# GpSimd instead of VectorE makes the four sums of weight blocks of each set in the first token group

### Which function is being tuned?

```python
def _trunk_layer(x, w_in, ...):
    proj = x @ w_in                      # (2080, 1024) @ (1024, 6152)
    x_a, gate_b, gate_c, z_a, q, k, v, f_logit, z_b, merge = jnp.split(proj, ...)
    u = gate_c * x_a                     # short causal convolution over u
    y_a = gate_b * conv * jax.nn.silu(z_a)
    att = _fox_attention(q, k, v, ...)   # forgetting attention, 8 heads of 64
    y_b = att * jax.nn.silu(z_b)
    g = jax.nn.sigmoid(merge)
    mixed = g_a * (y_a @ w_proj_a) + g_b * (y_b @ w_proj_b)
    y = _layer_norm(ALPHA * x + mixed @ w_out, ln_g, ln_b)
```

### Which lines change?

`sums_w` and `sum_w4` are issued on GpSimd instead of VectorE. Operations, operands, semaphores and waits are the same. On VectorE 96 instructions go. On GpSimd they stand in a loop over the 24 sets, behind the six `add_shift` of the start: four sums of set i, then `inverse_std` of the block of rows that is normalised in iteration i, if there is one. The `inverse_std` of blocks 12 to 17 follow behind the loop as before. PE's and ACT's programs are unchanged.

```diff
-            def sums_w(i):
-                dve.wait_ge(raw_in[i % 2], 32 * (i // 2) + 32)
-                dve.wait_ge(*lo_ready(i, 0))
-                dve.tensor_tensor(operand(i, 3), operand(i, 0), operand(i, 4), ALU.subtract).then_inc(w_sum, 1)
...
@@ VectorE, start
-            sums_w(0)
             low_x(0, 4)
@@ VectorE, iteration i
-                    sum_w4(0)
...
-                if more and made(i + 1, 1):
-                    sums_w(i + 1)
...
-                if more and made(i + 1, 6):
-                    sum_w4(i + 1)
@@ GpSimd
+            def sums_w(i):
+                pool.wait_ge(raw_in[i % 2], 32 * (i // 2) + 32)
+                pool.wait_ge(*lo_ready(i, 0))
+                pool.tensor_tensor(operand(i, 3), operand(i, 0), operand(i, 4), ALU.subtract).then_inc(w_sum, 1)
+                pool.tensor_tensor(operand(i, 4), operand(i, 4), operand(i, 5), ALU.add).then_inc(w_sum, 1)
+                if i:
+                    pool.wait_ge(*lo_ready(i - 1, 1))
+                pool.wait_ge(w_sum, 4 * i + 1)
+                pool.tensor_tensor(operand(i, 1), operand(i, 5), operand(i, 3), ALU.subtract).then_inc(w_sum, 1)
+
+            def sum_w4(i):
+                pool.wait_ge(*lo_ready(i, 2))
+                pool.wait_ge(w_sum, 4 * i + 3)
+                pool.tensor_tensor(operand(i, 6), operand(i, 2), operand(i, 1), ALU.subtract).then_inc(w_sum, 1)
...
-            for n in range(NBLK, NG * NBLK):
+            for i in range(PER):
+                sums_w(i)
+                sum_w4(i)
+                n = norm_at(i, 0)
+                if n is not None:
+                    inverse_std(n)
+            for n in range(2 * NBLK, NG * NBLK):
                 inverse_std(n)
```

### Where does the old version spend its time?

How to read it: one execution, slowest core, us unless ns; L and a number is a source line. 1 busy time by engine, 2 the same in 40 slices (tenths; PEclk the granted TensorE clock), 3 DMA queues, 4 the chain that set the end, 5 groups by cost and what they waited for, 6 DMA issues and landing times.

```text
span 1937.6 us, 28678 instructions
## 1 busy us (share of the span) xinstructions
PE 1871.6 (97%) x10615; PEld 1731.2 (89%) x10615; DVE 1282.3 (66%) x2247; ACT 848.6 (44%) x1531; POOL 201.8 (10%) x159
## 2 busy tenths in 40 slices
PE   4999999999999999999999999999999899999998
PEld 3899999999999999999999888778878799998885
DVE  7788988865464555535555488899986644455564
ACT  4455545544343334433333477777778710111000
POOL 4000000000000000000000203332323500000111
PEclk9999999999999999999999899999999999999999
DMA  5589898878888987879898917665654697665441
GB/s 186 196 293 327 289 319 305 280 260 282 297 281 307 311 263 251 267 255 309 263 301 258 227 28 138 132 130 123 129 113 140 186 363 262 241 185 157 141 143 61
DMA packets 272749, 435.97 MB, mean 225 GB/s; under 512 B 63236, under 2 KB 139156, under 8 KB 268476
## 3 DMA queue, kind: packets, MB, share of 16 engines
q1 hardware_dynamic: 266852, 425.63, 70.4%
q10 hardware_dynamic: 5760, 8.52, 1.2%
HBM read 285.18 MB, written 148.78 MB: 224 GB/s over the span
## 4 chain that ended last, share of the span: by engine, by line
PE 84%; DVE 7%; DMA 3%; issue 2%; ACT 2%; POOL 1%; SPq 1%; POOLq 0%; DVEq 0%; ACTq 0%
PE fr_b L614 4%; PE fr_c L614 4%; PE fr_c L615 4%; PE fr_c L616 4%; PE fr_b L615 4%; PE fr_b L616 4%; PE fr_a L615 4%; PE fr_a L616 4%; PE fr_a L614 4%; PE ln_b L2434 3%; PE ln_b L2435 3%; PE ln_b L2436 3%; PE at_o L1586 3%; PE at_m L1602 3%; PE at_s L1570 3%; PE at_s L1569 3%
## 5 line engine op out<-in xcount | busy, mean ns | idle before, releaser
L750 ACT ACTIVATE fr_wq<-fr_raw 128x512 fp32r<-128x512 f32 x288 | 177.9, 625 | 199.8 <-PE fr_d L616 133.8
L1679 DVE TENSOR_TENSOR at_p_lo<-at_s,at_p_hi 128x512 fp32r<-128x512 f32 (+1 forms) x320 | 191.8, 603 | 42.4 <-ACT at_s L1649 40.9
L1648 ACT ACTIVATE at_p_hi<-at_s 128x512 fp32r<-128x512 f32 (+1 forms) x320 | 169.8, 531 | 87.1 <-PE at_s L1570 51.4
L1016 DVE TENSOR_TENSOR fr_wq<-fr_raw,fr_wq 128x512 fp32r<-128x512 f32 x288 | 192.6, 683 | 10.0 <-ACT fr_wq L750 6.3
L614 PE MATMUL fr_b<-fr_xh,fr_wq 128*128 128x348 f32 x576 | 188.3, 327 | 10.4 <-DVE fr_u L1127 7.5
L614 PE MATMUL fr_c<-fr_xh,fr_wq 128*128 128x348 f32 x576 | 186.6, 324 | 4.7 <-DVE fr_wq L1016 2.4
L614 PE MATMUL fr_a<-fr_xh,fr_wq 128*128 128x348 f32 x576 | 187.7, 326 | 2.4 <-DVE fr_wq L1016 1.8
L615 PE MATMUL fr_a<-fr_xl,fr_wq 128*128 128x348 f32 x576 | 187.0, 325 | 0.0
L616 PE MATMUL fr_a<-fr_xh,fr_wq 128*128 128x348 f32 x576 | 186.4, 324 | 0.0
L616 PE MATMUL fr_b<-fr_xh,fr_wq 128*128 128x348 f32 x576 | 185.6, 322 | 0.0
L615 PE MATMUL fr_b<-fr_xl,fr_wq 128*128 128x348 f32 x576 | 185.5, 322 | 0.0
(11 more groups left out here) (322 smaller groups left out, 4581.1 us busy)
## 6 DMA issues: line engine op xcount, KB each, us to landing
fr_wq<-w_mixed SPq DMA_DIRECT2D x192, 512.0 KB, 5.5
fr_raw<-w_tiles SPq DMA_DIRECT2D x96, 512.0 KB, 5.6
w_mixed<-fr_wq SPq DMA_DIRECT2D x96, 512.0 KB, 4.6
mg_gates<-merge_gates SPq DMA_DIRECT2D x40, 416.0 KB, 4.9
fr_raw<-w_tiles SPq DMA_DIRECT2D x48, 256.0 KB, 5.4
merge_gates<-fr_res SPq DMA_DIRECT2D x32, 348.0 KB, 6.5
mixed<-mg_mixed ACTq DMA_DIRECT2D x40, 208.0 KB, 4.2
ln_h<-h_rows SPq DMA_DIRECT2D x16, 512.0 KB, 3.3
```

The lines of the kernel that those rows point to most:

```text
L750: act.activation(wh[:, idx], operand(i, idx), ACT.Copy).then_inc(w_hi[idx], 1)
L1016: dve.tensor_tensor(wl[:, idx], operand(i, idx), wh[:, idx].bitcast(F32), ALU.subtract).then_inc(w_lo[idx], 1)
L1648: act.activation(p_hi[:, r, cols], s_bank[r][:, cols], ACT.Exp, scale=SCALE)
L1679: dve.tensor_tensor(p_lo[:, r, cols], s_bank[r][:, cols], p_hi[:, r, cols].bitcast(F32), ALU.subtract)\
```

### What were the times without the change?

| | |
|---|---|
| median of three runs | 1940.94 us |
| the profiled execution: its span, first to last instruction | 1937.6 us |
| the profiled execution's own time | not recorded apart from the span; the median lies 3.3 us above it |
| PE busy | 1871.6 us, 97% |
| DVE busy | 1282.3 us, 66% |
| ACT busy | 848.6 us, 44% |
| POOL busy | 201.8 us, 10% |
| mean granted TensorE clock | 0.990 |
| first token group (sets 0 to 23) on the time axis | 35 to 400 us |
| sums of weight blocks on DVE | 4 x 24 = 96 instructions, 42.9 to 385 us |

### What was expected?

The prediction took PE, busy 97% of the span, as the bound. Its terms, 19.2 + 3.6 + 1.4 + 5.6 + 2.5 - 0.8 = 31.5 us, made a span of 1969.1 and, 3.3 above, a median of 1972.4, range 1953 to 1993.

### Did it help?

Slower: a run takes 1.4% more time than it did.

The changed kernel takes 1964.41 us (median of four runs, 1964.29 to 1968.37). The kernel before, now with a fourth run, has 1939.86 (1936.53 to 1942.6). The ratio is 1.0136, with a 95% interval of 1.0120 to 1.0151: slower by 24.5 us. The forecast was 1972.4 in a range of 1953 to 1993, so the sign was right and the size 8.0 us too high. The reasons were right only in part.

The account below looks back on a forecast made before the run.

Parts of the forecast that it names:

- 1, order of GpSimd's queue: Iterations 9 to 11, 15 to 17: sums queue behind a power that waits for line 983, delaying product 1; 19.2 us.
- 2, follow-up waits of product 3: After each of those six waits, VectorE's chain from product 1 to product 3 makes PE wait longer; 3.6 us.
- 3, clock: Half clock on PE behind the waits of iterations 9, 10, 15 and 16; 1.4 us, ends 0 and 9.
- 4, taps and `low_out`: Iterations 2, 8, 14, 20 (taps) and 4, 22 (`low_out`): these and the sums delay each other; 5.6 us.
- plain sets: Sets without normalised rows, taps or `low_out`: sums cost 0, ends -0 and +0.5 us for each of 10.
- 5, start: Start of the kernel: GpSimd's sums take port time between VectorE's two-input rows; 2.5 us, ends -1.5 and +3.5.
- 6, wait in set 4: Set 4: one PE wait of 0.8 us goes; -0.8 us.
- behind it: After the first group: nothing takes the loss back, as PE is busy there without gaps longer than 1.1 us.
- Bound: PE, busy 97%; plain sets leave VectorE room; relief gives at most some 7 us of waits in six sets.
- A: Rival: GpSimd and VectorE do not lock each other out on these shapes; 1956 us, chance 0.14.
- B: Rival: the lock spreads, each plain set loses 0.5 to 1 us, clock term at its end; 1990 us, chance 0.13.
- C: Rival: not slower, GpSimd's sums are never late and 7.4 us of waits go; 1933.5 us, chance 0.03.

Follow-up runs that it names:

- e2: The changed kernel, queue in the same order, with each sum of weight blocks made over one column of 512: 1934.34 us, ratio 0.9968.
- e1: The changed kernel with the power of iteration i behind the three sums of set i + 1, ahead of the fourth, on GpSimd: 1942.41 us, ratio 1.0013.
- e8: The changed kernel with 15 spare matmuls (12 in sets 12 and 18) on PE ahead of product 1 in the six sets: 1961.97 us, ratio 1.0120.
- e7: The changed kernel with each GpSimd sum replaced by three memsets of nearly its length, which read no SBUF: 1953.4 us, ratio 1.0077.
- e6: The kernel before with only the sums of sets 10 to 12 and 16 to 18 on GpSimd, power behind three sums: 1934.72 us, ratio 0.9980.
- e4: The kernel before, all sums on VectorE, three sums behind the statistics in iterations 9 to 11 and 15 to 17: 1945.65 us, ratio 1.0034.

### Why was the prediction right, and where it was not?

| term | predicted, us | found, us |
|---|---|---|
| 1, order of GpSimd's queue | +19.2 | +16.1 |
| 2, follow-up waits of product 3 | +3.6 | -3.3 |
| 3, clock | +1.4 | +10.1 |
| 4, taps and `low_out` | +5.6 | +2.3 |
| plain sets | 0 | +0.8 |
| 5, start | +2.5 | +3.0 |
| 6, wait in set 4 | -0.8 | 0 |
| first group | +31.5 | +28.9 |
| behind it | 0 | -4.0 |
| from span to median | 3.3 | 1.9 |

The last column's first row is the waits of the list less those of before; the second, 0.3 us of such waits left in the six sets where there were 3.6; the third is what is then left of 22.9 (22.9 - 16.1 + 3.3 = 10.1). The difference from the forecast is 2.6 + 4.0 + 1.4 = 8.0 us.

**Bound.** That the plain sets have slack was right: with sums that are nearly free, sets 2 to 9 gain nothing (e2). "Nearly all" of the waits of PE in the six was too much: they hold 3.6 of the 7.5 us for line 1127, and all 3.0 for the low part. The rest is 0.7 at the start, 0.84 in set 4 and 1.14 each in sets 24 and 48. The bound of some 7 us for the six holds.

**Cost of a sum.** 1.26 to 1.29 us undisturbed, predicted 1.32 from a shape of 64 rows. With the port they are longer, as the list of GpSimd's groups in the first token group says (busy us, mean ns):

```profile
L1301 POOL TENSOR_TENSOR fr_s<-fr_raw 128x512 f32<-128x512 f32 x24 | 35.9, 1496 | 0.0
L1296 POOL TENSOR_TENSOR fr_raw<-fr_raw 128x512 f32<-128x512 f32 x24 | 34.0, 1416 | 154.0 <-DVE fr_wq L1001 154.0
L1297 POOL TENSOR_TENSOR fr_raw<-fr_raw 128x512 f32<-128x512 f32 x24 | 33.2, 1381 | 0.0
L1306 POOL TENSOR_TENSOR fr_raw<-fr_raw,fr_s 128x512 f32<-128x512 f32 x24 | 32.2, 1340 | 15.8 <-DVE fr_wq L1001 14.5
```

135.3 us in all, forecast 127 or above.

**Term 1** was right in mechanism. e1 takes it away by the order alone. The forecast had each wait 0.5 to 0.6 too long: 3.14 for 3.75, 4.01 - 1.49 = 2.5 for 3.0, 2.32 and 2.44 for 2.9. The chain from line 983 is 6.7 and not 7.2.

**Terms 2 and 3** failed, and this was the weakest part of the reasoning. Both were worked out as if the other did not happen. The step that failed is "products 1, 6 and 2 have slack against term 2's chain; 0.7 a trio is left": the half clock lasts longer than the 3 us that I took. Behind the first wait it holds from 203.4 to 209.0 (window 206:209 above), 5.6 us of which half, 2.8, is lost, and it follows five of the six waits; behind the fifth it begins 0.8 us after PE has resumed. The five stretches at 0.50 are 203.4 to 209.1, 223.6 to 229.5, 243.2 to 246.6, 304.8 to 308.1 and 325.1 to 328.5, 21.7 us of work, so 10.8 are lost by the clock's own rows and 10.1 by subtraction. Both lie beyond the 9 that the forecast gave as the upper end of this term. Term 2 then has no waits left to grow. e8 separates them: at full clock the waits of product 3 are 5.08 us where before has 3.65, so term 2 by itself is +1.4; the clock is 3.6 net. Terms 2 and 3 together, 6.8, are near to the 5.0 predicted by luck.

**Term 4** was mis-sized. Taps add 0.20, 0.19, 0.06 and 0.56 us in sets 3, 9, 15 and 21, 1.0 in all where 4.8 was predicted; `low_out` 0.33 and 0.92, where 0.4 was predicted twice. The changed kernel's timeline of DVE and POOL in iteration 14:

```profile
282.23 2.82 DVE L1072 SCALAR_TENSOR_TENSOR fr_conv<-fr_u,fr_small,fr_conv 128x696 f32<-128x696 f32 x2
282.34 1.97 POOL L1301 TENSOR_TENSOR fr_s<-fr_raw 128x512 f32<-128x512 f32 x1
...
286.15 1.29 POOL L1306 TENSOR_TENSOR fr_raw<-fr_raw,fr_s 128x512 f32<-128x512 f32 x1 [1.85 <-DVE fr_wq L1001]
286.43 1.57 DVE L1001 TENSOR_TENSOR fr_wq<-fr_s,fr_wq 128x512 fp32r<-128x512 f32 x1
```

Only one sum meets the taps and not two, since the first two sums are done by then. The taps take 2.82 instead of 1.91, 0.9 late instead of 1.7, and the low part that product 1 needs ends at 288.00, with product 1 at 288.05: 0.06 late instead of 1.2. In e1's set 15, where the sums are not done by then, the taps take 3.60 us, and the 1.7 of the forecast is there.

**Plain sets** add 0.8, inside the ends given (0 to +0.5 for each of 10). e7 shows that all of it is the port.

**Term 5** is 3.0 for 2.5 against this profile of before, and 1.6 to 2.3 against the starts of e6 and e4. The changed kernel's timeline at the start, where GpSimd's sums of weights and VectorE's sums of token blocks alternate at the port:

```profile
39.48 2.67 DVE L1122 TENSOR_TENSOR fr_scr<-fr_ht 128x1392 f32<-128x1392 f32 x1
40.65 2.65 POOL L1301 TENSOR_TENSOR fr_s<-fr_raw 128x512 f32<-128x512 f32 x1
42.08 2.68 DVE L1123 TENSOR_TENSOR fr_ht<-fr_ht 128x1392 f32<-128x1392 f32 x1
```

A row of VectorE of 1.60 us alone takes 2.67 beside a sum, and a sum of 1.29 takes 2.65: each counts the other's length in its own. For the sum of the waits only one of the two may be added, as the forecast did.

**Term 6** did not happen: the wait in set 4 is 0.86 us now and was 0.84.

**Behind the first group** the forecast said that nothing takes it back. 1.3 us went, mostly at waits for weights by DMA that were in the profile and that I had left out as small; 2.9 is the longer half clock at the start of attention in the profile of before. So of the 8.0 us, 2.9 belong to neither kernel.

**The rivals.** A (no lock) put 1956 for it; e7 is nearly that kernel, without its reads, and takes 1953.4, but the change itself shows the lock in every place looked at. (By A's own terms the sum falls by 16.5 us, to 15; the "some 15 us lower" ahead of term 1 is that slip.) B (the lock spreads) has its sign, at 0.8 instead of 10 us. C would have needed the sums ahead of line 983: e1 does that, and lands at 1.0013 and not at C's 1933.5, since 8 us are then lost elsewhere. C's 7.4 us of waits don't all go either: 6.6 us in the six sets become 4.0.

### What carries over to other kernels?

When work moves to a nearly idle engine, look first at what stands ahead of it in that engine's queue: a power of one column that takes 0.55 us cost 22 of 24.5 us, because it waits for something late and holds four sums. What waits longest goes behind what could go now. And a queue order costs by the length of what it holds (6 us on VectorE, 23 on GpSimd, none with sums of one column), so the price has to be worked out on the engine to which it moves, with the port and the clock behind the wait in the same sum.

### What did the runs show that was not expected?

- Half clock and follow-up waits fill the same time. Behind product 1's waits of 3.14, 4.01, 2.32 and 3.14 us PE's first matmul took 0.60 to 0.66 us instead of 0.40 to 0.43. Half clock took over 10 us, and still only 3.6 net by e8.
- The length of a wait alone does not say whether the clock falls. 2.32 us at 243.11 was followed by half clock, 2.44 at 342.79 by a window at 1.00. Of e4's two waits of 2.04 us one was followed by half clock and one not, and in e7 the clock fell behind 2.31 us and stayed full behind 2.82. Nor does the first matmul say it: it took 0.42 us behind the second wait of 4.01, and the clock fell 0.8 us later.
- GpSimd's memset of 512 columns takes 0.53 us and its subtraction of the same 1.26 to 1.29, and beside the memsets VectorE's low parts keep their 0.68 us.
- Attention differed by 2.9 us between profiles of kernels with the same instructions there, and the start by up to 1.5, by where half clock fell. A single pair of profiles can't settle less than that. At full clock, in plain sets that a kernel does not change, the distance between two milestones agreed to 0.02 us.
